# Experts of a decoder step: one f32 product replaced by two products of rounded parts

## The diff under test

Only the passes of the experts change; all before and behind them stays.

- Weights: a gate, up or down block is split like in the dense mixer, into a rounded high part (ACT, into one of 5 buffers `ex_high`) and a low part (DVE, in place). Splits run EX_AHEAD = 4 blocks ahead of TensorE.
- Tokens and activations have a rounded high and low part side by side, so `eh` and `eact` hold 2 x 176 columns. A product becomes two matmuls: the high weights with all 352 columns, and the low weights with the 176 columns of the high part, which add to the left half. The sum of the two halves is taken when a bank is read: `tensor_reduce` on DVE replaces the direct reads.
- Gating: ACT takes silu from the summed gate in SBUF; POOL multiplies by the summed up, rounds and subtracts (`eactH`, `eactL`), behind its load of the next rows.
- Loads: two blocks of one matrix together, 1 MB each, into 5 slots (4 in the arena, one over `memkT`); the odd last gate and up block share a slot. The down weights have four slots of their own over `w_ring`, each for two blocks. A gate/up load waits for the slot's last pair, a down load for the pass before.
- Order: a pass begins on ACT and DVE with its own splits 0 to 3, and between them they take the last two block sums and the last three result rows of the pass before (in branches on p > 0, and once more behind the loop). The wait of TensorE for banks 2 and 3 ahead of the down blocks is gone; each activation block is waited for by itself in the first down block.
- The other new buffers lie over `xT` and `hT`, which are free by then.

```diff
 EXPERT_USES = [6, 5, 6, 5, 4, 4, 6, 6]
+EX_SLOTS, EX_DOWN, EX_HIGH, EX_OUT = 5, 4, 5, 4
+EX_PAIRS = FB // 2
+EX_LOADS = 2 * EX_PAIRS + 1
+EX_AHEAD = 4
+EX_USES = [len(range(s, EX_LOADS, EX_SLOTS)) for s in range(EX_SLOTS)]
 EPS = 1e-6
 MLA_SCALE = QH ** -0.5
...
+        eact, q = placed("eact", q, FB, 2, SLOTS)
+        eh, q = placed("eh", q, KT, 2, SLOTS)
...
+        gu_at = [("arena", q + i * pair) for i in range(EX_SLOTS - 1)] + [("memkT", 0)]
+        gu_slots = [both(f"gu_pair{i}", [KT, 2 * P], over, at) for i, (over, at) in enumerate(gu_at)]
+        down_slots = [both(f"down_pair{i}", [FB, 2 * P], "w_ring", i * FB * 2 * P * 4) for i in range(EX_DOWN)]
...
+        ex_high = [rounded(f"ex_high{i}", [FB * P], "xT", i * FB * P * 4) for i in range(EX_HIGH)]
...
+        def gu_load(m):
+            f, up = m // 2, m % 2
+            return (2 * (f // 2) + up, f % 2) if f < 2 * EX_PAIRS else (2 * EX_PAIRS, up)
+        def expert_parts(m):
+            if m < 2 * FB:
+                j, half = gu_load(m)
+                raw_pair, low_pair = gu_slots[j % EX_SLOTS]
+                top = ex_high[m % EX_HIGH][:, 0:KT * P].rearrange("p (k c) -> p k c", k=KT)
+            else:
+                j, half = divmod(m - 2 * FB, 2)
+                raw_pair, low_pair = down_slots[j % EX_DOWN]
+                top = ex_high[m % EX_HIGH].rearrange("p (k c) -> p k c", k=FB)
+            c = slice(half * P, (half + 1) * P)
+            return raw_pair[:, :, c], low_pair[:, :, c], top
...
+        def expert_done(eng, p, m, back=0):
+
+            eng.wait_ge(high_free, p * BLOCKS + (EX_HIGH + m + 1 - back * BLOCKS))
...
+            def expert_product(out, low, top, x, first, last, slot_used):
+                if first:
+                    pe.matmul(out[:, 0:2 * SLOTS], top, x.rearrange("p a b -> p (a b)"), start=True, stop=False)
+                mm = pe.matmul(out[:, 0:SLOTS], low, x[:, 0, :], start=False, stop=False)
+                if slot_used is not None:
+                    mm.then_inc(slot_used, 1)
+                if not first:
+                    mm = pe.matmul(out[:, 0:2 * SLOTS], top, x.rearrange("p a b -> p (a b)"), start=False, stop=last)
+                if last:
+                    mm.then_inc(high_free, 1)
...
-                    for k in range(2 * FB):
-                        s, r = k % WS, k // WS
-                        f, bk = k // 2, 2 * (k % 2) + k // 2 % 2
-                        pe.wait_ge(w_loaded[s], p * 32 + 16 * (w0[s] + r + 1))
+                    for m in range(2 * FB):
+                        f, up = m // 2, m % 2
+                        bk = 2 * up + f % 2
+                        j, half = gu_load(m)
+                        _, low, top = expert_parts(m)
+                        pe.wait_ge(split, p * BLOCKS + split0 + m + 1)
                         pe.wait_ge(bank_free[bk], p * per[bk] + f0[bk] + f // 2)
                         for kt in range(KT):
-                            mm = pe.matmul(bank[bk][:, 0:SLOTS], w_ring[:, s, kt, :], hTe[:, kt, :],
-                                           start=(kt == 0), stop=(kt == KT - 1))
-                        mm.then_inc(w_used[s], 1)
+                            expert_product(bank[bk], low[:, kt, :], top[:, kt, :], eh[:, kt], kt == 0, kt == KT - 1,
+                                           w_used[j % EX_SLOTS] if half and kt == KT - 1 else None)
...
-                    for bk in (2, 3):
-                        pe.wait_ge(bank_free[bk], p * per[bk] + f0[bk] + per[bk])
...
-                            mm = pe.matmul(bank[bk][:, 0:SLOTS], d_ring[:, s, f * P:(f + 1) * P], acte[:, f, :],
-                                           start=(f == 0), stop=(f == FB - 1))
-                        mm.then_inc(d_used[s], 1)
+                            if i == 0:
+                                pe.wait_ge(act_split, p * FB + loops["act0"] + f + 1)
+                            expert_product(bank[bk], low[:, f, :], top[:, f, :], eact[:, f], f == 0, f == FB - 1,
+                                           d_used[j % EX_DOWN] if half and f == FB - 1 else None)
...
+            def halves_of(b):
+                return b[:, 0:2 * SLOTS].rearrange("p (a n) -> p n a", a=2)
+            def block_out(p, i, back=0):
+                expert_done(dve, p, 2 * FB + i, back)
+                dve.tensor_reduce(yTe[:, i % EX_OUT, :], halves_of(bank[4 + i % 2]), X, ALU.add).then_inc(bank_free[4 + i % 2], 1)
             with dve.Fori(0, PASSES) as p:
                 with dve.If(p < n_passes):
-                    dve.wait_ge(d_used[DS - 1], p * 2 + d0[DS - 1])
+                    def low_part(m):
+                        raw_block, low, top = expert_parts(m)
+                        dve.wait_ge(high, p * BLOCKS + split0 + m + 1)
+                        dve.tensor_tensor(low, raw_block, top.bitcast(F32), ALU.subtract).then_inc(split, 1)
+                    low_part(0)
+                    low_part(1)
+                    with dve.If(p > 0):
+                        block_out(p, KT - 2, back=1)
+                    low_part(2)
+                    with dve.If(p > 0):
+                        block_out(p, KT - 1, back=1)
+                    low_part(3)
                     for f in range(FB):
-                        k, bg, bu = 2 * f + 1, f % 2, 2 + f % 2
-                        dve.wait_ge(w_used[k % WS], p * 2 + w0[k % WS] + k // WS + 1)
-                        dve.wait_ge(bank_free[bg], p * per[bg] + f0[bg] + f // 2 + 1)
-                        dve.tensor_tensor(acte[:, f, :], sge[:, f % 2, :], bank[bu][:, 0:SLOTS], ALU.mult)\
-                           .then_inc(bank_free[bu], 1)
-                    for i in range(KT):
-                        dve.wait_ge(d_used[i % DS], p * 2 + d0[i % DS] + i // DS + 1)
-                        dve.tensor_copy(yTe[:, i, :], bank[4 + i % 2][:, 0:SLOTS]).then_inc(bank_free[4 + i % 2], 1)
+                        bg, bu = f % 2, 2 + f % 2
+                        expert_done(dve, p, 2 * f)
+                        dve.tensor_reduce(gate_sum[:, f % 2, :], halves_of(bank[bg]), X, ALU.add).then_inc(bank_free[bg], 1)
+                        low_part(2 * f + EX_AHEAD)
+                        expert_done(dve, p, 2 * f + 1)
+                        dve.wait_ge(act_split, p * FB + loops["act0"] + f - 1)
+                        dve.tensor_reduce(up_sum[f % 2], halves_of(bank[bu]), X, ALU.add).then_inc(bank_free[bu], 1)
+                        if f < FB - 1:
+                            low_part(2 * f + 1 + EX_AHEAD)
+                    for g in range(4):
+                        dve.wait_ge(h_high, p * 4 + KT + 4 + g + 1)
+                        dve.tensor_tensor(ehL[:, 2 * g:2 * g + 2, :], bank[6 + g % 2][:, 0:2 * SLOTS].rearrange("p (a b) -> p a b", a=2),
+                                          ehH[:, 2 * g:2 * g + 2, :].bitcast(F32), ALU.subtract)\
+                           .then_inc(bank_free[6 + g % 2], 1)
+                        if g == 1:
+                            low_part(2 * FB + EX_AHEAD - 1)
+                    for i in range(1, KT - 1):
+                        block_out(p, i - 1)
+                        if EX_AHEAD + i - 1 < KT:
+                            low_part(2 * FB + EX_AHEAD + i - 1)
+            block_out(n_passes, KT - 2, back=1)
+            block_out(n_passes, KT - 1, back=1)
...
+            def rows_of_block(p, i, back=0):
+                act.wait_ge(yx, p * KT + (KT + i + 1 - back * KT))
+                act.activation(yrow[0:ROWS, :, i * P:(i + 1) * P],
+                               bank[6 + i % 2][0:ROWS, 0:2 * P].rearrange("p (a b) -> p a b", a=2),
+                               ACT.Copy).then_inc(bank_free[6 + i % 2], 1)
             with act.Fori(0, PASSES) as p:
                 with act.If(p < n_passes):
+                    def high_part(m):
+                        raw_block, _, top = expert_parts(m)
+                        expert_loaded(act, p, m)
+                        act.wait_ge(high_free, p * BLOCKS + m + 1)
+                        act.activation(top, raw_block, ACT.Copy).then_inc(high, 1)
+                    high_part(0)
+                    high_part(1)
+                    with act.If(p > 0):
+                        rows_of_block(p, KT - 3, back=1)
+                    high_part(2)
+                    high_part(3)
+                    with act.If(p > 0):
+                        rows_of_block(p, KT - 2, back=1)
+                        rows_of_block(p, KT - 1, back=1)
                     for f in range(FB):
-                        k, bg, bu = 2 * f, f % 2, 2 + f % 2
-                        act.wait_ge(w_used[k % WS], p * 2 + w0[k % WS] + k // WS + 1)
-                        act.wait_ge(bank_free[bu], p * per[bu] + f0[bu] + f // 2)
-                        act.activation(sge[:, f % 2, :], bank[bg][:, 0:SLOTS], ACT.Silu).then_inc(bank_free[bg], 1)
+                        high_part(2 * f + EX_AHEAD)
```

(66 more changed lines are left out.)

59 lines of the change are left out of this document (47 added, 12 removed).

## The computation

```python
def swiglu(h, wg, wu, wd):
    return (jax.nn.silu(h @ wg) * (h @ wu)) @ wd

def moe(h, w_router, wg, wu, wd):
    probs = jax.nn.softmax((h @ w_router).astype(F32), -1)
    top_p, top_i = lax.top_k(probs, TOP_K)
    top_p = top_p / jnp.sum(top_p, -1, keepdims=True)
    gates = jnp.sum(jax.nn.one_hot(top_i, N_EXPERTS, dtype=F32) * top_p[..., None], -2).astype(h.dtype)
    out = jnp.zeros_like(h)
    for e in range(N_EXPERTS):
        out = out + gates[..., e:e + 1] * swiglu(h, wg[e], wu[e], wd[e])
    return out
```

## Where the time went without the edit

| | us |
|---|---|
| median of 3 runs | 2487.69 (2487.55 to 2489.44) |
| profiled execution, its own time | 2483.87 |
| span of the profiled execution | 2481.9 |
| PE busy | 2176.7 (88% of the span) |
| DVE busy | 766.2 |
| ACT busy | 473.6 |
| POOL busy | 249.9 |

### Profiler output for the unedited kernel

One profiled execution on the slowest core, in us unless ns is written; L12 is line 12 of the kernel. 1 busy time (PEld: TensorE's weight loads), 2 busy tenths in 40 slices (PEclk: granted clock), 3 DMA queues, 4 the chain that ended last, 5 costly groups with the idle time before them and its releaser, 6 DMA issues.

```text
span 2481.9 us, 33642 instructions
## 1 busy us (share of the span) xinstructions
PE 2176.7 (88%) x13666; PEld 1955.2 (79%) x13666; DVE 766.2 (31%) x1437; ACT 473.6 (19%) x1033; POOL 249.9 (10%) x336
## 2 busy tenths in 40 slices
PE   4899898885879999997888799998699999999992
PEld 4788797773769999995754577776699999999991
DVE  2345566436132232222234367713000000000003
ACT  1243422213032122211123201002110111011101
POOL 0100101020003202200200023200100000000001
PEclk8999999956789999998998589988799999999996
DMA  7322000021213242342240236420988997899883
GB/s 198 85 68 68 28 1 4 20 86 43 68 42 87 64 116 86 81 115 63 87 178 17 80 151 234 181 77 1 265 214 203 247 240 209 202 256 232 212 197 124
DMA packets 452942, 305.99 MB, mean 123 GB/s; under 512 B 22381, under 2 KB 435456, under 8 KB 448704
## 3 DMA queue, kind: packets, MB, share of 16 engines
q1 hardware_dynamic: 433812, 225.74, 35.0%
q0 software_dynamic: 19024, 78.72, 9.1%
HBM read 276.42 MB, written 28.14 MB: 123 GB/s over the span
## 4 chain that ended last, share of the span: by engine, by line
PE 65%; issue 19%; DVE 6%; POOL 4%; DMA 2%; ACT 1%; POOLq 0%; DVEq 0%; ACTq 0%; SPq 0%
PE bank L1182 17%; PE bank L514 12%; PE bank L1211 8%; PE bank L1093 6%; POOL actL L2237 2%; PE bank L721 2%; PE bank L706 1%; PE bank L716 1%; PE bank L1110 1%; POOL actH L2234 1%; PE bank L872 1%; PE bank L876 1%; PE bank L874 1%; PE bank L1012 1%; PE bank L998 1%
## 5 line engine op out<-in xcount | busy, mean ns | idle before, releaser
L1182 PE MATMUL bank<-arena,w_ring 128*128 128x176 f32 x2816 | 425.2, 314 | 4.6 <-issue 4.6
L1182 PEld LDWEIGHTS bank<-arena,w_ring 128*128 128x128 f32 x2816 | 423.1, 191 | 6.6 <-issue 6.6
L514 PE MATMUL bank<-hT,w_ring 128*128 128x260 f32 x1600 | 364.0, 390 | 17.2 <-DVE hT L1234 16.0
L514 PEld LDWEIGHTS bank<-hT,w_ring 128*128 128x128 f32 x1600 | 309.7, 194 | 67.5 <-DVE hT L1234 16.8
L1211 PE MATMUL bank<-arena 128*128 128x176 f32 x1408 | 219.6, 313 | 0.0
L1211 PEld LDWEIGHTS bank<-arena 128*128 128x128 f32 x1408 | 210.2, 190 | 0.0
L1766 DVE TENSOR_TENSOR arena<-arena,bank 128x176 f32<-128x176 f32 x88 | 29.7, 337 | 432.2 <-PE bank L1182 432.2
L1804 ACT ACTIVATE arena<-bank 128x512 f32<-128x512 f32 (+4 forms) x200 | 86.6, 455 | 391.8 <-PE bank L514 202.0
L872 PE MATMUL bank<-hH,gu_high 128*128 128x260 f32 x704 | 142.4, 283 | 18.9 <-DVE w_low L1494 18.9
L1093 PE MATMUL bank<-arena 128*128 128x256 f32 x640 | 152.2, 390 | 3.9 <-DVE arena L1624 3.9
L874 PE MATMUL bank<-hL,gu_high 128*128 128x260 f32 x704 | 142.7, 284 | 0.0
(11 more groups left out here) (447 smaller groups left out, 2732.5 us busy)
## 6 DMA issues: line engine op xcount, KB each, us to landing
w_ring<-in_we_gate SPq DMA_DIRECT2D x88, 512.0 KB, 7.2
w_ring<-in_we_up SPq DMA_DIRECT2D x88, 512.0 KB, 7.3
arena<-in_we_down SPq DMA_DIRECT2D x64, 704.0 KB, 6.8
w_ring<-in_w_in_a SPq DMA_DIRECT2D x26, 512.0 KB, 3.9
w_ring<-in_w_gate SPq DMA_DIRECT2D x22, 512.0 KB, 3.8
w_ring<-in_w_up SPq DMA_DIRECT2D x22, 512.0 KB, 3.9
arena<-in_w_down SPq DMA_DIRECT2D x16, 704.0 KB, 5.5
slots<-arena POOLq DMA_DIRECT2D x4, 2560.0 KB, 19.1
```

The costliest lines, as they stand in the source:

```text
L514: mm = pe.matmul(out[i][:, 0:hi - lo], w_ring[:, s, kt, :], rhs[:, kt, lo:hi], start=(kt == 0), stop=(kt == KT - 1))
L1182: mm = pe.matmul(bank[bk][:, 0:SLOTS], w_ring[:, s, kt, :], hTe[:, kt, :], start=(kt == 0), stop=(kt == KT - 1))
```

## A guess before measuring

TensorE bounds the experts' stage; a pass of 71.0 + 1.5 + 2.6 + 1.5 = 76.6 us against 83.3 saves 53.6 us over 8 passes, net 51 after a later start: 2433 us profiled, 2437 median, range 2384 to 2487.

## Timing with the edit

New time over old: 0.9835, so faster.

The changed kernel takes 2444.80 us (median of 4 runs, 2443.80 to 2449.16) against 2487.62 of the kernel before: a ratio of 0.9835, 95% interval 0.9815 to 0.9856, 43 us less. The forecast was 2437, 51 less. The profiled execution took 2443.8 us (span 2442.2); it stands against 2483.87.

What follows compares the result with a forecast made beforehand.

Steps and rivals of the forecast that it cites:

- The bound: Experts' stage: TensorE alone sets its time; other engines' added work falls into idle time as long as it fits.
- The product: Experts' matmuls: two rounded records, 149.3 and 119.6 ns, take 269 ns (265 to 278) in place of 298.5.
- the f32 row of equal streaming time: 352-column matmul: priced at 149.3 ns, like an f32 record of 176 columns at two clocks a column.
- The rival that hides the loads: Experts' matmuls: weight loads hide altogether, a product takes 226 ns, time about 2384 us; chance 0.10.
- The seams: Between a pass's stretches: turn 2.6, result transposes 1.5, end 1.5 us; a rival adds three to six, 2463 to 2487, chance 0.12.
- The turn: Turn of the next tokens between gate/up and down: 1.74 us becomes 2.6 us a pass.
- The end: End of a pass: one sum of 0.52 us replaces a copy of 0.35 us; 1.3 becomes 1.5 us.
- The start: First pass: PE's first block starts at 1765.9 in place of 1763.32, 2.5 us later.
- What was priced at nothing: Weight splits on ACT and DVE, memory loads, POOL's write-back ahead of the gating: all hidden behind TensorE, no time added.
- the estimate by that rule: Experts' DVE work: POOL also stops DVE, whose sum per f reaches up to 5.0 us, over PE's 4.30.
- The rival that POOL sets the pace: Gating behind the write-back: an f takes 4.7 us, a pass 86.5, time about 2516 us; chance 0.13.
- The write-back: POOL's queue: write-back of rows delays a pass's first gating to about 11.5 us in, where it could start at 5.

Runs made afterwards that it cites:

- the runs of 88 and 256 columns: Changed kernel with the low-weights matmul at 88 columns in place of 176: 2483.79 us (0.9973); at 256 columns: 2450.86 us (0.9875).
- The sooner sums: Changed kernel with both left-over block sums of the last pass ahead of the third low part on DVE: 2437.20 us, ratio 0.9829.
- three matmuls: Changed kernel with the 352-column matmul split into two of 176, so three 176-column matmuls a product: 3249.70 us, ratio 1.3094.
- the other opening: Changed kernel with left-over block sums (DVE) and row copies (ACT) put ahead of a pass's first splits: 2481.64 us, ratio 0.9998.
- the run with 256 columns: Changed kernel with matmuls of 176, 176 and 256 columns (the last with low weights) in place of 352 and 176: 2624.56 us, ratio 1.0575.

## Looking back

### Why the prediction came out as it did

**The bound** was right: TensorE alone sets the gate/up stretch before and after, and the ratio lies on the side forecast.

**The product**, 269 forecast, 273 measured, but each half was off, and it is luck that the sum is so near: the two errors, 11 ns too little and 7 too much, nearly cancel. For the long matmul I chose the f32 row of equal streaming time, 149.3; it takes 160. The dense row of 260 columns that I used for the other half would have given it: 119.6 / 260 = 0.46 ns a column, 162 for 352. I read its surplus as a fixed 11 ns; it goes with the columns (80 for 176, 119.6 for 260, 160 for 352). The short one at 119.6 was too much, the floor is 113. In the stretch: 48.21 us against 47.3.

**The rival that hides the loads** falls with the runs of 88 and 256 columns: a load of weights hides only behind the matmul directly ahead. The Trainium skill, TensorE: Matmul & The Clock Gate, section "Back-to-back issue gap", has a formula for a lone matmul that gives an estimated 149 and 76 ns, 225 a product; the trace, which has a stream of loads and matmuls and no lone one, has 273. And the run without the low matmul speaks against its 2384 too: TensorE with only 160 to 162 ns a product at full clock comes to 2388, though at a lower mean clock (0.873).

**The seams.** The turn is 2.25 us, forecast 2.6. The end is 2.32, forecast 1.5: I priced one sum, but it stands behind a low part of 1.21 us on DVE's queue. The sooner sums give 0.57 back. The start is 3.5 us late, forecast 2.5. Sum of the terms: (0.9 - 0.35 + 0.1 + 0.8) x 8 + 1.0 = 13 us more than forecast by the profiled run, which is 10.8 higher than 2433 (the first and the last pass take 1.3 us of it back); by the medians 7.8. ACT loads its table twice a pass and not once (16 times 1.28 us in 8 passes); behind the first block of the stage PE didn't wait for it.

**What was priced at nothing** cost PE nothing: DVE is busy 55.0 us a pass (58 forecast), ACT 42.9 (42.6). POOL takes 3.2 us per f and not 1.5, so that it stayed under PE's 4.4 was closer than the forecast had it: its subtraction over 176 columns has a minimum of 556 ns and a median of 1424, and stands while a DVE subtraction runs (those that met none took 556 to 575), as the one of the earlier trace rows did at its longest. In ns, min/median/max, with DVE's:

```profile
L2481 POOL TENSOR_TENSOR eact<-arena,eact x88: 556/1424/1867, 1776.0 to 2366.3; 128x176 fp32r<-128x176 f32 x88
...
L1859 DVE TENSOR_TENSOR gu_pair_low<-gu_pair,ex_high x176: 1205/1215/1607, 1765.4 to 2356.1; 128x1024 fp32r<-128x1024 f32 x176
```

The other direction is there too, behind the median: 25 of these 176 DVE subtractions took 1.32 to 1.61 us, and in each a POOL operation had begun first and was still running. DVE's then ends some 1.08 us behind the end of POOL's, as here (POOL, then DVE):

```profile
2093.10 0.57 POOL L2481 TENSOR_TENSOR eact<-arena,eact 128x176 fp32r<-128x176 f32 x1
...
2093.40 1.34 DVE L1859 TENSOR_TENSOR gu_pair_low<-gu_pair,ex_high 128x1024 fp32r<-128x1024 f32 x1
```

That is the rule of the Trainium skill, SBUF — State Buffer, section "Who interferes with whom", in both directions. But POOL seldom came first, and those 25 lost 5 us together in 8 passes, and PE waited for none of them. So the estimate by that rule, DVE at up to 5.0 us per f, did not come about. The rival that POOL sets the pace needed 4.3 us per f and had 3.2; the doubled rounding shows that one operation more already costs 2 us a pass. The write-back lets the first gating of a pass start 9.2 us in (11.5 forecast); it delays ACT's silu by 1.9 us at most, 12.8 in 7 passes, as forecast, and PE not at all. The loads were hidden as forecast, but without the spare that the forecast saw: one slot less costs 66 us.

**What I missed** is the clock. I named it only as part of a gap in the seams. Three runs with as many products (88 columns, three matmuls, the other opening) lost 37 to 805 us against the changed kernel: with 88 columns all of it because the clock was granted at half, with the others a part of it (with three matmuls some 180 are the loads, by the run with 256 columns).

### What to carry to other kernels

Take the time of a product from the distance of matmul starts in each order (long behind long, short behind short), not from one row: here a short matmul costs at least the load of a block of weights, and fewer columns in it saved nothing and lost the clock in places. When a change makes the bounding engine faster, price the seams and the order on the other queues as carefully as the product: here the other opening order alone takes the whole gain back. A load that is hidden may be hidden by its last buffer; doubling the suspect or taking one slot away shows it.

### What the runs showed of the hardware

- Weight load of 128 columns of rounded f32: 113 ns from matmul to matmul at full clock, 213 at half (the run with three matmuls). The Trainium skill, TensorE: Matmul & The Clock Gate, section "LDWEIGHTS (loading the stationary operand)", gives columns/1.2, an estimated 107 ns; the trace agrees at full clock within 6%, and has twice that at half.
- Rounded matmuls stream at 0.45 to 0.46 ns a column at full clock (80 ns for 176, 160 to 162 for 352 in the run without the low matmul); an f32 product is two records of 149.3 ns for 176 columns, 0.85 ns a column each.
- Loading the same weights again for the next matmul costs the full load (112 ns for 176 columns, the run with 176, 176 and 256).
- A POOL operation and a DVE subtraction of two SBUF inputs don't run side by side in the changed kernel: whichever began second ended 0.34 to 0.44 us (POOL) or some 1.08 us (DVE) behind the end of the first.
- The clock was granted at half in stretches in which PE never stood: with 176 columns in each of three matmuls in all gate/up stretches of a stage of 1430 us, with 352 and 88 for 44 us in one pass; with 176, 176 and 256 only at the start of the stage and behind the ends of passes, and back at full within 7 us.
